# Cross attention's value products in pairs of heads: 512 moving columns out of two ring slots

### What does this kernel compute?

```python
hc, mn = rmsnorm(x, g_cross), rmsnorm(mem, g_mem)
q = jnp.einsum('bsd,de->bse', hc, w_cq).reshape(B, S, 4, 256)
k, v = jnp.split(jnp.einsum('bmd,de->bme', mn, w_ckv), 2, axis=-1)   # v is what the change computes otherwise
s = jnp.einsum('bshd,bmhd->bhsm', q, k) * (256 ** -0.5)
p = jax.nn.softmax(s, axis=-1)
o = jnp.einsum('bhsm,bmhd->bshd', p, v).reshape(B, S, D_MODEL)
x = x + jnp.einsum('bse,ed->bsd', o, w_co)
# then: x += relu(RMSNorm(x) @ W1)^2 @ W2, and the final RMSNorm
```

### What does the change do?

The two slots of a pair of value chunks are read as one operand of 2 x 256 = 512 columns, so a bank holds one tile of memory tokens for two heads, where it held two tiles for one head. The value chunks move from 41, 46, 47, 48 to 41, 42, 47, 48, and the query projection from 42 to 45 to 43 to 46. Scores, softmax and the turns of the weights are put inside the second pair, the weighted sum of heads 0 and 1 too. Both slots of a pair are held until its second tile is done; the first halves are given free in the middle of that tile (`vx_half`).

```diff
-BRANCH, W_OUT, W_CQ = 32, 37, 42
-VX = (41, 46, 47, 48)
+BRANCH, W_OUT, W_CQ = 32, 37, 43
+VX = (41, 42, 47, 48)
...
-        w_hi_t = [sb(f"w_hi{s}", CW, dt=F32R) for s in range(W_RING)]
-        w_lo_t = [sb(f"w_lo{s}", CW, dt=F32R) for s in range(W_RING)]
+        w_hi_all, w_lo_all = sb("w_hi_all", W_RING, CW, dt=F32R), sb("w_lo_all", W_RING, CW, dt=F32R)
+        w_hi_t = [w_hi_all[:, s, :] for s in range(W_RING)]
+        w_lo_t = [w_lo_all[:, s, :] for s in range(W_RING)]
...
+        def pair_slots(c):
+            a, b = c % W_RING, (c + 1) % W_RING
+            return slice(min(a, b), max(a, b) + 1, max(a, b) - min(a, b)), a > b
...
             def split_hi(c):
                 act.wait_ge(raw_in[RAW_SLOT[c]], 16 * RAW_TURN[c])
-                if c >= W_RING:
+                pair = [i // 2 for i in range(XH) if VX[i] == c - W_RING]
+                if pair:
+                    act.wait_ge(vx_half, pair[0] + 1)
+                elif c >= W_RING:
                     act.wait_ge(w_used, c - W_RING + 1)
                 for b in range(2):
+                    if pair and b:
+                        act.wait_ge(w_used, c - W_RING + 1)
                     cols = slice(b * CW // 2, (b + 1) * CW // 2)
...
# ScalarE
-            for h in range(XH):
-                cross_exp(h)
-            split_hi(VX[2] + 2)
+            cross_exp(0)
+            cross_exp(1)
+            turned_k("qx1", qxT, 4)
+            split_hi(W_CO)
+            cross_exp(2)
+            cross_exp(3)
             turned_k("xp0", xpT, 0)
+            act.activation(rt[:, 15:16], ones[:, :], ACT.Sqrt)
+            mem_values(1, 0)
             turned_k("xp1", xpT, 4)
-            act.activation(rt[:, 15:16], ones[:, :], ACT.Sqrt)
-            mem_value(2)
-            split_hi(VX[3] + 2)
             cross_out_hi(0)
-            mem_value(3)
+            mem_values(1, 1)
+            split_hi(W_CO + 1)
+            cross_out_hi(1)
             split_hi(W_CO + 2)
-            cross_out_hi(1)
             split_hi(W_CO + 3)
...
# VectorE
+            cross_max(0)
+            cross_norm(0)
+            split_lo(W_CO)
+            cross_max(1)
+            cross_norm(1)
...
-            split_lo(VX[3] + 2)
             cross_out_lo(0)
+            split_lo(W_CO + 1)
+            cross_out_lo(1)
             split_lo(W_CO + 2)
-            cross_out_lo(1)
             split_lo(W_CO + 3)
...
# TensorE
+            def mem_values(pair, mt, beside):
+                c = VX[2 * pair]
+                slots = pair_slots(c)[0]
+                chunk_ready(c + 1)
+                mem_free(4 + 2 * pair + mt)
+                tokens = slice(mt * P, mt * P + P)
+                for k in range(KD):
+                    if k in beside:
+                        beside[k]()
+                    cols = slice(k * MEM, k * MEM + MEM)
+                    ins = product(bank[(4, 7)[mt]][:, :], mem_hi[:, k, tokens], mem_lo[:, k, tokens],
+                                  w_hi_all[:, slots, cols], w_lo_all[:, slots, cols], k == 0, k == KD - 1)
+                    if mt and k == KD // 2 - 1:
+                        ins.then_inc(vx_half, 1)
+                if mt:
+                    ins.then_inc(w_used, 2)
+                else:
+                    ins.then_inc(vx_done, 1)
...
-            mem_values(0)
-            norm_turn("nc1", xn[0], 1, XN_CROSS[1])
+            mem_values(0, 0, {})
+            mem_values(0, 1, {0: lambda: norm_turn("nc1", xn[0], 1, XN_CROSS[1])})
...
+            mem_values(1, 0, {0: lambda: cross_scores(0), 1: lambda: query_turn(1), 3: lambda: cross_scores(1),
+                              6: lambda: weights_turn(0)})
+            mem_values(1, 1, {1: lambda: weights_turn(1), 2: lambda: cross_weighted(0)})
             cross_weighted(1)
-            mem_values(3)
-            cross_weighted(2)
-            cross_weighted(3)
             pe.wait_ge(xo_lo, 1)
             split_chunk(W_CO, bank[0][:, :], own, 0)
```

More of the change, by code:

```diff
@@ L249, in hybrid_block @@
         gate_read, gate_ready, mg_mul, mg_done = sem("gate_read"), sem("gate_ready"), sem("mg_mul"), sem("mg_done")
-        mem_out, x_add = sem("mem_out"), sem("x_add")
+        mem_out, vx_done, vx_half, x_add = sem("mem_out"), sem("vx_done"), sem("vx_half"), sem("x_add")
         qx_out, xs_done, xmax, xneg, xexp, xnorm, xpv, xo_hi, xo_lo = (
@@ L557, in mem_key, with mem_values @@
                 act.activation(kx[:, 2 * i:2 * i + 2, :], token_view(bank[(4, 7)[i % 2]][:, :], 2), ACT.Copy).then_inc(mem_out, 1)
-            def mem_value(i):
-                act.wait_ge(w_used, VX[i] + 1)
-                act.activation(vx[:, :, i * MEM:i * MEM + MEM], token_view(bank[(4, 7)[i % 2]][:, :], 2), ACT.Copy).then_inc(mem_out, 1)
+            def mem_values(pair, mt):
+                act.wait_ge(*((w_used, VX[2 * pair + 1] + 1) if mt else (vx_done, pair + 1)))
+                c0, swapped = pair * NCOL, pair_slots(VX[2 * pair])[1]
+                dst = token_view(vx[:, mt, c0:c0 + NCOL], 2)
+                act.activation(dst[:, ::-1, :] if swapped else dst, token_view(bank[(4, 7)[mt]][:, :], 2), ACT.Copy)\
+                    .then_inc(mem_out, 1)
             split_hi(KX[0] + 2)
@@ L593, in _ @@
             turned_k("nc0", own_hi, 0)
-            split_hi(VX[0] + 2)
+            split_hi(W_CQ)
             act.wait_ge(tr_done, TURN["mg1"] + 1)
@@ L598, in _ @@
             root(G_CROSS)
-            mem_value(0)
+            mem_values(0, 0)
             turned_k("nc1", own_hi, 4)
-            for c in range(3):
-                split_hi(W_CQ + c + 2)
+            split_hi(W_CQ + 1)
+            mem_values(0, 1)
+            for c in range(2, 5):
+                split_hi(W_CQ + c)
             act.wait_ge(rs_done, G_CROSS + 1)
@@ L607, in _ @@
             load(gain[0][:, :], g_final.partition_broadcast(P), gain_in[0])
-            split_hi(W_CQ + 5)
+            split_hi(VX[3])
             turned_k("qx0", qxT, 0)
@@ L611, in _ @@
             act.activation(xn[1][:, NCOL:D], bank[3][:, :], ACT.Copy, scale=rs[:, N_CROSS:N_CROSS + 1]).then_inc(qx_out, 1)
-            split_hi(VX[1] + 2)
-            turned_k("qx1", qxT, 4)
-            mem_value(1)
             def cross_exp(h):
@@ L1029, in _, with cross_max @@
             add_half(W_OUT + 3, 1, xn[0], gain[0])
-            split_lo(VX[0] + 2)
+            split_lo(W_CQ)
             rsqrt(G_CROSS)
             turned_low_k("nc1", own_lo, own_hi, 4)
[L1033 to L1036, removed]
+            for c in range(1, 6):
+                split_lo(W_CQ + c)
+            def cross_max(b):
                 dve.wait_ge(xs_done, b + 1)
@@ L1040, in _, with cross_norm @@
                 dve.tensor_scalar(neg_x[:, 2 * b:2 * b + 2], mx_x[:, 2 * b:2 * b + 2], -XSCALE, None, ALU.mult).then_inc(xneg, 1)
-            for b in range(2):
+            def cross_norm(b):
                 dve.wait_ge(xexp, 2 * b + 2)
@@ L1045, in _ @@
                     dve.tensor_scalar(xp[:, h, :], xp[:, h, :], den_x[:, h:h + 1], None, ALU.mult).then_inc(xnorm, 1)
-            split_lo(VX[2] + 2)
+            cross_max(0)
[3 more added lines that the diff above has]
+            cross_norm(1)
             def cross_out_lo(b):
@@ L1497, in _ @@
             split_chunk(W_CQ + 3, bank[3][:, :], own, 1, lambda: query_turn(0))
[L1498 to L1519, removed]
-                pe.wait_ge(tr_act, TURN[f"xp{b}"] + 1)
[L1522 to L1529, removed]
@@ L1531, in _, with cross_scores @@
-            cross_weighted(0)
+            def cross_scores(b):
+                if b == 0:
+                    pe.wait_ge(x_add, 2)
+                    pe.wait_ge(mem_out, 4)
+                pe.wait_ge(tr_act, TURN[f"qx{b}"] + 1)
+                for h in range(2 * b, 2 * b + 2):
+                    for kk in range(2):
+                        ins = pe.matmul(bank[b][:, h % 2 * MEM:h % 2 * MEM + MEM], qxT[:, 2 * h + kk, :], kx[:, 2 * h + kk, :],
+                                        start=kk == 0, stop=kk == 1)
+                ins.then_inc(xs_done, 1)
@@ new lines, in weights_turn, with cross_weighted @@
+            def weights_turn(b):
+                pe.wait_ge(xnorm, 2 * b + 2)
+                transposes(f"xp{b}", [xp[:, 2 * b + n // 2, n % 2 * P:n % 2 * P + P] for n in range(4)])
+            def cross_weighted(b):
+                pe.wait_ge(tr_act, TURN[f"xp{b}"] + 1)
+                for mt in range(2):
+                    pe.wait_ge(mem_out, XH + 2 * b + mt + 1)
+                    for h in range(2 * b, 2 * b + 2):
+                        for part in range(2):
+                            block = 2 * (h % 2) + part
+                            ins = pe.matmul(bank[2 + b][:, block * P:block * P + P],
+                                            vx[:, mt, h * MEM + part * P:h * MEM + part * P + P], xpT[:, 2 * h + mt, :],
+                                            start=mt == 0 and block == 0, stop=mt == 1 and block == 3)
+                ins.then_inc(xpv, 1)
```

### What did one profiled run look like?

The page is one execution under the profiler, slowest core; times in us unless marked ns, Lnnn a source line. Parts: engine busy times, 40 slices in busy tenths (PEclk is TensorE's granted clock), DMA queues, the critical chain, the costliest instruction groups (busy, mean ns, idle before and its releaser), DMA issues.

```text
span 412.4 us, 5841 instructions; the slowest of 8 cores (408.2 to 412.4 us)
## 1 busy us (share of the span) xinstructions
PE 398.9 (97%) x2287; PEld 332.5 (81%) x2287; DVE 316.7 (77%) x457; ACT 268.4 (65%) x364; POOL 0.8 (0%) x6
## 2 busy tenths in 40 slices
PE   6999999999899999989999999999999999999994
PEld 2788888988677778767799897989988788888883
DVE  1797856459988858698874698884569999999985
ACT  3792812255764396777785648785667877888772
POOL 0000000000000000000000000000000000000000
PEclk9899999999999999999999999999999999999999
DMA  7987161049993834866569998999448999999931
GB/s 169 348 283 292 44 194 69 2 138 294 332 356 104 277 131 149 260 204 205 201 203 294 340 341 276 314 261 360 151 171 281 290 332 327 342 342 347 339 151 51
DMA packets 16011, 98.64 MB, mean 239 GB/s; under 512 B 2288, under 2 KB 2544, under 8 KB 5104
## 3 DMA queue, kind: packets, MB, share of 16 engines
q1 hardware_dynamic: 15552, 97.55, 71.6%
q10 hardware_dynamic: 432, 0.73, 0.8%
HBM read 97.74 MB, written 0.52 MB: 238 GB/s over the span
## 4 chain that ended last, share of the span: by engine, by line
PE 82%; DVE 9%; DMA 5%; ACT 1%; issue 1%; SPq 0%; DVEq 0%; ACTq 0%
PE bank L1156 22%; PE bank L1158 22%; PE bank L1157 21%; DVE w_lo L719 6%; DMA raw<-in_weights 5%; PE bank L1144 5%; PE bank L1426 2%; PE bank L1427 2%; PE bank L1428 2%; PE bank L1352 1%; PE bank L1379 1%; PE bank L1526 1%; PE bank L1506 1%; ACT w_hi L362 1%; PE bank L1291 1%
## 5 line engine op out<-in xcount | busy, mean ns | idle before, releaser
L719 DVE TENSOR_TENSOR w_lo<-raw,w_hi 128x1024 fp32r<-128x1024 f32 x168 | 196.6, 1219 | 40.0 <-ACT w_hi L362 38.8
L362 ACT ACTIVATE w_hi<-raw 128x1024 fp32r<-128x1024 f32 x168 | 167.6, 1052 | 38.6 <-PE bank L1158 21.1
L1156 PE MATMUL bank<-w_hi,own_hi 128*128 128x512 f32 x208 | 83.9, 403 | 1.3 <-DVE w_lo L719 0.6
L1158 PE MATMUL bank<-w_hi,own_lo 128*128 128x512 f32 x208 | 81.3, 391 | 0.0
L1157 PE MATMUL bank<-w_lo,own_hi 128*128 128x512 f32 x208 | 81.1, 390 | 0.0
L1156 PEld LDWEIGHTS bank<-w_hi,own_hi 128*128 128x128 f32 x208 | 39.1, 188 | 11.3 <-DVE gates L973 1.7
L1156 PE MATMUL bank<-w_hi,act_hi 128*128 128x512 f32 (+1 forms) x120 | 43.7, 364 | 2.9 <-DVE w_lo L713 2.9
L1158 PEld LDWEIGHTS bank<-w_hi,own_lo 128*128 128x128 f32 x208 | 39.0, 188 | 8.6
L1157 PEld LDWEIGHTS bank<-w_lo,own_hi 128*128 128x128 f32 x208 | 39.1, 188 | 7.2
L1158 PE MATMUL bank<-w_hi,act_lo 128*128 128x512 f32 (+1 forms) x120 | 43.2, 360 | 0.0
L1157 PE MATMUL bank<-w_lo,act_hi 128*128 128x512 f32 (+1 forms) x120 | 43.0, 359 | 0.0
(11 more groups left out here) (190 smaller groups left out, 594.4 us busy)
## 6 DMA issues: line engine op xcount, KB each, us to landing
raw<-in_weights SPq DMA_DIRECT2D x84, 1024.0 KB, 8.2
x_feat<-in_x_turned SPq DMA_DIRECT2D x8, 384.0 KB, 12.1
gates<-in_gate_bias SPq DMA_DIRECT2D x1, 1024.0 KB, 9.9
raw<-in_weights SPq DMA_DIRECT2D x1, 768.0 KB, 10.2
gain<-in_g_mem SPq DMA_DIRECT2D x1, 512.0 KB, 16.9
gain<-in_g_cross SPq DMA_DIRECT2D x1, 512.0 KB, 16.8
mem_tile<-in_mem SPq DMA_DIRECT2D x1, 512.0 KB, 13.1
xn<-in_mem SPq DMA_DIRECT2D x1, 512.0 KB, 13.7
```

What stands on the lines that cost most here:

```text
L362: act.activation(w_hi_t[c % W_RING][:, cols], raw[RAW_SLOT[c]][:, cols], ACT.Copy).then_inc(w_hi, 1)
L719: dve.tensor_tensor(w_lo_t[c % W_RING][:, cols], raw[RAW_SLOT[c]][:, cols], w_hi_t[c % W_RING][:, cols].bitcast(F32), ALU.subtract).then_i ...
L1156: pe.matmul(dst, hi, whi, start=first, stop=False)
L1158: return pe.matmul(dst, lo, whi, start=False, stop=last)
```

### How long did it take before?

| | |
|---|---|
| time before, median of 3 runs | 414.32 us (414.11 to 414.81) |
| profiled execution: its own time, and its span | 414.18 us, 412.4 us |
| TensorE (PE) busy | 398.9 us, 97% of the span |
| VectorE (DVE), ScalarE (ACT) busy | 316.7 us (77%), 268.4 us (65%) |
| PE, DVE and DMA on the chain that ended last | 82%, 9%, 5% |
| 258 to 276 us: PE, DVE, ACT busy | 18.0, 16.1, 14.7 us |
| 276 to 300 us: PE, DVE, ACT busy | 24.0, 11.6, 14.4 us |
| 308 to 325 us: PE, DVE, ACT busy | 17.0, 16.8, 14.5 us |

### What was expected?

TensorE was taken to bound the kernel from 258.6 to 300 us, then VectorE's low halves until 325 us; -1.0 + 1.2 + 1.1 + 0.4 = +1.7 us gave 416.0 us, with 8 chances in 10 between 414.8 and 417.2.

### Faster or slower?

New time over old: 1.0055, so slower.

The changed kernel's time is 1.0055 times that of the kernel before (95% interval 1.0037 to 1.0073), which on 414.32 us is 416.6 us: slower by 2.3 us (1.5 to 3.0). Executions in which some cores ran at a clearly lower granted clock, 3 of 8 before and 5 of 8 after, are left out of the ratio; the others took 415.83, 416.36 and 416.69 us.

What follows compares the result with a forecast made beforehand.

Steps and rivals of the forecast that it cites:

- the tail: Behind the second pair: chunk 50's split moves there, VectorE gets 2.36 us more, about 1.1 us arrives at the end.
- the waits inside the second pair: Second pair: chunk 48's low half barely ready in time and little slack around the softmax, +0.4 us together, an estimate.
- products merged to 512 columns: Both pairs on TensorE: 192 value products of 256 columns become 96 of 512, saving 1.0 us, half in each pair.
- wait for chunk 42 ahead of the first pair: First value product: TensorE, ready at 258.61, waits 1.2 us for VectorE's low halves of 41 and 42, ending at 259.84.
- a hole of 1.30 us: VectorE's idle time ahead of 305.98 us, claimed as the only room for its 2.36 us more behind the second pair.
- The strongest way to the other side: Chunk 50 begins inside the pair, later chunks partly make good the first wait: 413.4 us; faster by over 0.2% got 0.08.
- The other half of that way: At the first pair: the wait at 258.6 us is partly made good by the later chunks; no size of its own.

### Why was the prediction right?

The forecast was slower, at 416.0 us; the time is 416.6 us, from the ratio 1.0055 (1.0037 to 1.0073). The direction and the two main terms held; three sizes were off, and it was luck that their errors partly cancelled: the tail was put 0.34 us too high, the waits inside the second pair 0.55 us too low. The loss of 2.11 us in the stretch from the transposes ahead of chunk 40 to the MLP's first squared block (69.20 to 71.31 us) is nearly the whole +2.3 us, and it adds up:

| term | forecast | measured | from |
|---|---|---|---|
| products merged to 512 columns | -1.0 | -0.88 | the same kernel with 256 columns: 72.19 against 71.31 us |
| wait for chunk 42 ahead of the first pair | +1.2 | +1.28 | start of the first value product: 3.26 to 4.54 us |
| tail behind the second pair | +1.1 | +0.76 | 22.77 to 23.53 us |
| waits inside the second pair | +0.4 | +0.95 | 0.58 + 0.17 us of gaps, and 0.10 us more for each of two score blocks |
| sum | +1.7 | +2.11 | |

That the sum closes to the hundredth is chance too, for two small terms are left out of it that nearly cancel: 0.12 us more behind the first wait, and some 0.14 us that the new order in the second pair saves beside the merging.

**The main cause is the first pair's need for both of its chunks at once.** A value product used to start when chunk 41 was split; now it needs chunk 42 as well, whose low half VectorE finishes 1.2 us after TensorE is free (259.33 against 257.88 + 0.23 = 258.11 us). With that low half left out the wait vanished and the stretch was 1.43 us shorter. With the first pair undone altogether, and the second kept, it was 69.47 us, 1.84 us shorter than in the changed kernel, and the time was 0.9996 (0.9977 to 1.0015) of the kernel before. The forecast read this off the times of two rows, the end of VectorE's block at 259.84 and TensorE's first value product at 258.61 us, and that held to 0.1 us; nothing ahead of it had been touched.

**The tail: the right place, too large, and only half of the cause.** The forecast took chunk 50's low half, 2.36 us on VectorE, less a hole of 1.30 us, and let 1.1 us arrive at the end. At the first residual sum 0.95 us had arrived (6.48 us behind the first product of chunk 49 before, 7.43 us after), at the MLP's first block 0.76 us: the forecast took VectorE's chain for gapless up to there, but from that sum to the MLP's block it took 16.26 us before and 16.10 us after, so small waits in it took up 0.2 us. And it named VectorE alone. Leaving out VectorE's part gave back 0.48 us, leaving out ScalarE's high half of the chunk as well gave back 0.97 us, because the high halves of chunks 50 and 51 now stand behind one another on ScalarE. What moved behind the pair is the split of a chunk on both engines.

**Inside the second pair: the term most wrongly sized.** The forecast put 0.4 us, as an estimate, on the wait for chunk 48 and the softmax together. The traces have 0.95 us. The wait for chunk 48 (0.58 us) comes from the first pair too, by a cost that the forecast charged to the second pair alone: the first pair also holds two of three slots. Chunk 44 could be split only from the middle of its second tile on, VectorE was idle for 2.46 and 1.43 us around it, and the low halves of chunks 45 to 48 then stood in one block of 9.20 us, which ended at 282.80 us where chunk 48 was done at 280.39 us before. From the first product behind the first pair to the first score product it took 11.98 us in the changed kernel, and still 11.98 us with the low half of chunk 42 left out and 11.97 us with products of 256 columns, so this wait is a second one and no echo of the first. With the first pair undone there is no gap at either block of scores. The other wait (0.17 us), for the turned queries, comes from the place of their copy behind two exponentials in ScalarE's list; the kernel with the first pair undone also put the copy ahead of them again, so it can't tell the two apart.

**The saving** was worked out from a pitch rounded to 0.23 us for 512 columns and from all products standing in a row. With the pitches of an undisturbed row, 0.2267 and 0.12 us, it would have been put at 96 x 0.0133 = 1.28 us, so that 1.0 us came near the measured 0.88 us is in part luck of rounding. In the first pair, where they nearly do, it was 0.54 us; in the second, cut up by scores and turns, it was 0.34 us. It reached the MLP's first block in full.

The strongest way to the other side, 413.4 us, needed chunk 50 to begin inside the pair by the half release of a slot. It could not: ScalarE's list has the copy of the pair's values in front of that split, and the copy waits for the end of the pair (it starts at 301.07, the split at 301.56 us). The half release that the change adds does nothing for the second pair; in the first, chunk 44's first piece began by it 2.66 us ahead of its second (269.51 and 272.17 us). The other half of that way, that the wait at the first pair would be made good later, failed as well: its whole 1.3 us arrived.

That these are costs of place and not of work is shown by the kernel before: with the same three pieces of splitting (the low half of chunk 42, both halves of chunk 50) left out of it, its stretch was 69.19 us against 69.20 us.

### What carries over to other kernels?

Before operands of two ring slots are merged into one instruction, compare two times in the trace: when the engine was ready for the first slot, and when the second slot's last producer ended. If the second is later, the difference is a wait that the merging adds, and here that wait (1.28 us) was more than both merged pairs saved (0.88 us). Then look at the other end: a ring of three slots with two held leaves room to prepare one chunk and no second, so preparation that ran in idle time moves behind the merged work, and it is priced on every engine that takes part in it, not on the busiest alone. An early release is worth nothing where the engine that should use it has something else in front of it in its list.

### What did the runs show of the hardware?

In an undisturbed row, twelve products of 512 columns, each with its own weight load, took 2.72 us from start to start, 0.2267 us each, and twelve of 256 columns 1.44 us, 0.12 us each: doubling the columns saves 2 x 0.12 - 0.2267 = 0.0133 us for each merged pair of products, under 6%. This is all that the merging had to win. The 256 further columns cost 0.1067 us, 0.417 ns each, which is one period of 2.4 GHz (the granted clock in this stretch was 1.00, which is that level); so 0.0133 us of each pitch don't depend on the columns.

The Trainium skill, in "TensorE: Matmul & The Clock Gate", section "Wait — 56ns, not 53.3ns?", has about 2.5 ns of fixed cost for each matmul back to back at 2.4 GHz; by that figure the merging of 192 products to 96 would have saved an estimated 96 x 0.0025 = 0.24 us. This case's traces, whose products each have a weight load of their own, have 13.3 ns per product, five times that, and the measured 0.88 us decides.

A wait cost more here than its idle time: the block of eight score matmuls took 1.64 us from its start to the next product when TensorE had waited ahead of it, and 1.54 us when it hadn't, and the first product behind a wait held up its successor by 0.11 us.
